# Expert rows summed in memory by an accumulating scatter, with two sums per token, in place of eight stored pair rows

## The edit

The scatter adds its rows in memory to one of two [512, 1024] sums, `sum_dram[0]` for even blocks and `sum_dram[1]` for odd ones, addressed by the token alone. So that two additions to one row never run at once, each scatter first waits until the last one of its own sum has landed, that of two blocks before. Both sums are zeroed by two DMAs (2 MB each, in pieces of 1 KB) that SyncE issues between two weight loads of the attention stage. Behind the last scatter 4 MB are read in eight loads instead of 16 MB in twelve; VectorE adds the two sums at full width, TensorE has no part in it, and ScalarE takes one sum of squares per tile of 128 tokens instead of two. VectorE forms the sum of tile n+1 ahead of the norm of tile n. The place of a row among its token's eight isn't computed any more: the table for the index products has two columns of three terms instead of three.

```diff
@@ -124,7 +123,7 @@
     dil_dram = nc.dram_tensor("dil_dram", [2, S, 264], F32, kind="Internal").ap()
     mod2_dram = nc.dram_tensor("mod2_dram", [2, D], F32, kind="Internal").ap()
     xn_dram = nc.dram_tensor("xn_dram", [S, D], F32, kind="Internal").ap()
-    pair_dram = nc.dram_tensor("pair_dram", [S * TOPK, D], F32, kind="Internal").ap()
+    sum_dram = [nc.dram_tensor(f"sum_dram_{a}", [S, D], F32, kind="Internal").ap() for a in range(2)]
 
     with ExitStack() as ctx:
         def sb(name, shape, dt=F32):
...
@@ -211,7 +210,7 @@
         rows_h = [rounded(f"rows_h_{i}", C_HTS + 2048 * i, 1024).rearrange("p (k s) -> p k s", k=KD) for i in range(2)]
         rows_l = [rounded(f"rows_l_{i}", C_HTS + 2048 * i + 1024, 1024).rearrange("p (k s) -> p k s", k=KD)
                   for i in range(2)]
-        pairs = [at(8192 * i, 8192).rearrange("p (q d) -> p q d", q=TOPK) for i in range(PBUF)]
+        sums = [at(4096 * a, 4096).rearrange("p (n d) -> p n d", n=NT) for a in range(2)]
         fin = at(C_XG, 4096).rearrange("p (n d) -> p n d", n=NT)
 
 
...
@@ -269,14 +268,13 @@
         selb = at(C_AT, 128).bitcast(BF16).rearrange("p (n e) -> p n e", n=NT)
         wt = at(C_ACT + 1280, 256).rearrange("p (n e) -> p n e", n=NT)
         wsum = sb("wsum", [P, NT])
-        kth = at(C_OH + 256, 256).rearrange("p (n e) -> p n e", n=NT)
         posm = sb("posm", [P, NT, NE])
-        rhs9 = shared[:, :].bitcast(BF16).rearrange("p (n e c a) -> p n e c a", n=NT, e=NE, c=3)
+        rhs6 = shared[:, 0:768].bitcast(BF16).rearrange("p (n e c a) -> p n e c a", n=NT, e=NE, c=2)
         tri = sb("tri", [P, P], BF16)
         onesb = sb("onesb", [P, P], BF16)
 
         slot_id = at(C_WR + 512, 640).rearrange("p (b s) -> p b s", b=5)
-        info = sb("info", [P, NE + OVF, 3])
+        info = sb("info", [P, NE + OVF, 2])
         idx_t = sb("idx_t", [P, 4, 1], U32)
         idx_r = sb("idx_r", [P, 4, 1], U32)
 
...
@@ -493,6 +491,12 @@
             sp.dma_start(ebias[:], e_bias[0].partition_broadcast(P)).then_inc(s_rows, 16)
             for u in range(WSLOTS, UNITS + GATE_UNITS):
                 w_unit(u)
+                if u == UNITS:
+
+                    sp.wait_ge(pool_c, 12)
+                    for a in range(2):
+                        sp.dma_start(sum_dram[a].rearrange("(p a) (b f) -> p (a b) f", a=NT, b=4),
+                                     bview(zero_row[:], 0, [[0, 4 * NT], [1, 256]])).then_inc(s_zero, 16)
                 if u == DIL_UNIT + 2:
 
                     sp.wait_ge(s_dil, 80)
...
@@ -627,21 +631,10 @@
                 sp.wait_ge(s_wd[k + 1], (NE // RING + 1) * 16)
             sp.wait_ge(s_scatter[0], (NE // RING + 1) * 16)
             for n in range(NT):
-                if n >= PBUF:
-
-                    sp.wait_ge(pe_sum, n - PBUF + 1)
-
-                src = pair_dram[n * P * TOPK:(n + 1) * P * TOPK, :].rearrange("(p q) d -> p q d", q=TOPK)
-                buf, b = pairs[n % PBUF], n % PBUF
-                sp.dma_start(buf[:, :, 512:1024], src[:, :, 512:1024]).then_inc(s_pair[2][b], 16)
-                if n >= PBUF:
-
-                    sp.wait_ge(dve_sum, 2 * (n - PBUF) + 1)
-                for i in range(2):
-                    sp.dma_start(buf[:, 4 * i:4 * i + 4, 0:512],
-                                 src[:, 4 * i:4 * i + 4, 0:512]).then_inc(s_pair[i][b], 16)
+                for a in range(2):
+                    sp.dma_start(sums[a][:, n, :], sum_dram[a][n * P:(n + 1) * P, :]).then_inc(s_sum[a][n], 16)
             for n in range(NT):
-                sp.wait_ge(dve_fin, 2 * n + 2)
+                sp.wait_ge(dve_fin, n + 1)
                 sp.dma_start(out[0, n * P:(n + 1) * P, :], fin[:, n, :]).then_inc(s_out, 16)
             sp.wait_ge(s_out, 16 * NT)
 
...
@@ -716,17 +710,14 @@
                       channel_multiplier=0, allow_small_or_imprecise_dtypes=True).then_inc(pool_c, 1)
 
 
-            pool.memset(rhs9[:, :, :, 0, 2], 0.0).then_inc(pool_c, 1)
+            pool.memset(rhs6[:, :, :, 0, 2], 0.0).then_inc(pool_c, 1)
             for n in range(NT):
-                pool.iota(rhs9[:, n, :, 0, 0], pattern=[[0, NE]], base=0, channel_multiplier=1,
+                pool.iota(rhs6[:, n, :, 0, 0], pattern=[[0, NE]], base=0, channel_multiplier=1,
                           allow_small_or_imprecise_dtypes=True).then_inc(pool_c, 1)
-                pool.iota(rhs9[:, n, :, 1, 0], pattern=[[0, NE]], base=0, channel_multiplier=TOPK,
-                          allow_small_or_imprecise_dtypes=True).then_inc(pool_c, 1)
-                pool.memset(rhs9[:, n, :, 0, 1], 128.0 * n - 1024.0).then_inc(pool_c, 1)
-                pool.memset(rhs9[:, n, :, 1, 1], 1024.0 * n - 8192.0).then_inc(pool_c, 1)
-
-
-            last_token, last_pair = pool.to_reg(S - 1), pool.to_reg(S * TOPK - 1)
+                pool.memset(rhs6[:, n, :, 0, 1], 128.0 * n - 1024.0).then_inc(pool_c, 1)
+
+
+            last_token = pool.to_reg(S - 1)
 
             def gather(n, k):
 
...
@@ -737,12 +728,18 @@
                                         bass.IndirectOffsetOnAxis(ap=idx_t[:, k, :], axis=0),
                                         bounds_check=last_token, oob_is_err=False).then_inc(s_gather[k], 16)
 
-            def scatter(n, k):
+            def scatter_add(n, k, a, before_it, added):
                 pool.wait_ge(act_y, n + 1)
                 pool.wait_ge(dve_y, n + 1)
+
+                if added is None:
+                    pool.wait_ge(s_zero, 32)
+                else:
+                    pool.wait_ge(s_scatter[before_it], added)
                 pool.sem_inc(pool_seq, 1)
-                pool.indirect_dma_start(pair_dram, bass.IndirectOffsetOnAxis(ap=idx_r[:, k, :], axis=0), ysb[k], None,
-                                        bounds_check=last_pair, oob_is_err=False).then_inc(s_scatter[k], 16)
+                pool.indirect_dma_start(sum_dram[a], bass.IndirectOffsetOnAxis(ap=idx_r[:, k, :], axis=0), ysb[k], None,
+                                        bounds_check=last_token, oob_is_err=False,
+                                        compute_op=ALU.add).then_inc(s_scatter[k], 16)
 
             def low_quarter(n, s, b, q):
 
@@ -755,7 +752,8 @@
                     gather(e + AHEAD, (k + AHEAD) % RING)
                 low_quarter(e + 2, (k + 2) % RING, k % 2, QUARTERS - 1)
                 if not isinstance(e, int) or e:
-                    scatter(e - 1, (k - 1) % RING)
+                    scatter_add(e - 1, (k - 1) % RING, (k - 1) % 2, k % RING,
+                                None if isinstance(e, int) and e <= 2 else 16 * (2 * i + k // RING))
 
             for q in range(QUARTERS):
                 low_quarter(0, 0, 0, q)
...
@@ -774,18 +772,21 @@
                     period(i, k)
             for e in range(NE // TURN * TURN, NE):
                 period(e // TURN, e % TURN)
-            scatter(NE - 1, (NE - 1) % RING)
+            scatter_add(NE - 1, (NE - 1) % RING, (NE - 1) % 2, (NE - 3) % RING, 16 * ((NE - 3) // RING + 1))
             passes = pool.value_load(ovlist[0:1, 65:66], min_val=0, max_val=16)
+            with pool.If(passes > 0):
+                pool.wait_ge(s_scatter[2], NE // RING * 16)
+                pool.wait_ge(s_scatter[0], (NE // RING + 1) * 16)
             with pool.If(passes > 1):
                 with pool.Fori(0, passes - 1) as i:
                     for k in range(OVF):
-                        scatter(NE + 2 * i + k, k + 1)
+                        scatter_add(NE + 2 * i + k, k + 1, k, k + 1, i * 16 + NE // RING * 16)
                         gather(NE + 2 * i + 2 + k, k + 1)
                     for k in range(OVF):
                         low_quarter(NE + 2 * i + 2 + k, k + 1, k, QUARTERS - 1)
             with pool.If(passes > 0):
                 for k in range(OVF):
-                    scatter(NE + 2 * (passes - 1) + k, k + 1)
+                    scatter_add(NE + 2 * (passes - 1) + k, k + 1, k, k + 1, passes * 16 + (NE // RING - 1) * 16)
 
 
         @block.scalar
...
@@ -1010,12 +1011,8 @@
                 overflow_pass(passes - 1, False)
 
             for n in range(NT):
-                act.wait_ge(pe_sum, n + 1)
-                act.activation(ysh[:, n, 512:1024], bank[4 + n % 2][:, :], ACT.Square,
-                               accum_out=ss2[:, n:n + 1]).then_inc(act_fss, 1)
-                act.wait_ge(dve_sum, 2 * n + 2)
-                act.activation(ysh[:, n, 0:512], fin[:, n, 0:512], ACT.Square,
-                               accum_out=ss[:, n:n + 1]).then_inc(act_fss, 1)
+                act.wait_ge(dve_sum, n + 1)
+                act.activation(ysh[:, n, :], fin[:, n, :], ACT.Square, accum_out=ss[:, n:n + 1]).then_inc(act_fss, 1)
                 act.wait_ge(dve_fv, n + 1)
                 act.activation(rt[:, n:n + 1], var[:, n:n + 1], ACT.Sqrt).then_inc(act_fsd, 1)
 
...
@@ -1395,16 +1392,11 @@
             link(dve.tensor_scalar(wsum[:], wsum[:], ROUTED / 2, None, ALU.mult))
```

(84 more changed lines are left out.)

## The computation

```python
def routed_experts(h, eidx, ew, we_gate, we_up, we_down):
    ...
    def step(acc, blk):
        tok, wts, e = blk
        y = swiglu(h[tok], we_gate[e], we_up[e], we_down[e]) * wts[:, None]
        return acc.at[tok].add(y), None
    ...

def reference(...):
    ...
    y = moe_ffn(h.reshape(B * S, D), ...)      # shared expert + routed experts
    x = x + gt2 * y.reshape(B, S, D)
    return rmsnorm(x, g_final)
```

## Where the time went without the edit

| | |
|---|---|
| median of 3 runs | 1349.82 us (1347.67 to 1358.2) |
| the profiled execution, its own time | 1348.55 us |
| span of its profile | 1346.8 us |
| TensorE busy over the span | 1247.4 us (93%) |
| VectorE, ScalarE, GpSimd busy | 60%, 41%, 36% |
| DMA: moved, mean rate | 333.72 MB, 248 GB/s |

### Profiler output for the unedited kernel

How to read it: one execution, slowest core, us unless ns; L and a number is a source line. 1 busy time by engine, 2 the same in 40 slices (tenths; PEclk the granted TensorE clock), 3 DMA queues, 4 the chain that set the end, 5 groups by cost and what they waited for, 6 DMA issues and landing times.

```text
span 1346.8 us, 16725 instructions
## 1 busy us (share of the span) xinstructions
PE 1247.4 (93%) x5462; PEld 873.8 (65%) x5463; DVE 805.3 (60%) x1503; ACT 551.6 (41%) x856; POOL 486.5 (36%) x326
## 2 busy tenths in 40 slices
PE   1899999999999998888999999999999999999856
PEld 1777787877775445455676777677677767767522
DVE  8536501432453345769877777777777777777327
ACT  3332223433331013034556555555665555566211
POOL 1334443224551003113454454445445444444200
PEclk9799999999999999899999999999999999999878
DMA  9767533023117231347899998999999999999278
GB/s 356 237 219 235 179 94 94 17 62 113 50 30 289 104 146 48 126 164 292 301 374 355 348 359 330 344 353 341 345 365 352 378 371 380 361 374 356 103 259 306
DMA packets 118096, 333.72 MB, mean 248 GB/s; under 512 B 18691, under 2 KB 67362, under 8 KB 89250
## 3 DMA queue, kind: packets, MB, share of 16 engines
q1 hardware_dynamic: 97936, 299.48, 60.4%
q0 software_dynamic: 19008, 33.60, 6.6%
q10 hardware_dynamic: 1106, 0.05, 0.0%
HBM read 328.82 MB, written 39.90 MB: 274 GB/s over the span
## 4 chain that ended last, share of the span: by engine, by line
PE 63%; DVE 7%; DMA 2%; POOL 1%; ACT 1%; issue 1%; SPq 0%; DVEq 0%; POOLq 0%; ACTq 0%
PE bank L2013 26%; PE bank L2033 17%; PE bank L1999 4%; PE bank L1911 4%; PE bank L1716 2%; PE bank L1874 2%; DMA arena<-pair_dram 2%; PE bank L1922 1%; PE bank L1938 1%; PE bank L2021 1%; PE bank L1828 1%; PE bank L1877 1%; DVE arena L1554 1%; POOL w_lo L673 1%; DVE gu_lo L1499 1%
## 5 line engine op out<-in xcount | busy, mean ns | idle before, releaser
L929 ACT CAST gu_hi<-arena 128x1024 fp32r<-128x1024 f32 x264 | 263.1, 1051 | 0.0
L2033 PE MATMUL bank<-arena 128*128 128x512 f32 x528 | 243.3, 604 | 12.7 <-DVE arena L1511 12.7
L1499 DVE TENSOR_TENSOR gu_lo<-arena,gu_hi 128x1024 fp32r<-128x1024 f32 x195 | 232.8, 1222 | 0.3
L736 POOL DMA_INDIRECT arena<-xn_dram,idx_t x66 | 82.5, 1251 | 387.5 <-DVE idx_t L1486 350.8
L673 POOL TENSOR_TENSOR gu_lo<-arena,gu_hi 128x1024 fp32r<-128x1024 f32 x69 | 171.8, 2493 | 132.9 <-ACT gu_hi L929 131.2
L2013 PE MATMUL bank<-gu_hi,rows_h 128*128 128x512 f32 x528 | 212.0, 401 | 1.4 <-DVE arena L1454 1.4
L2013 PE MATMUL bank<-gu_hi,rows_l 128*128 128x512 f32 x528 | 206.6, 391 | 0.0
L2013 PE MATMUL bank<-gu_lo,rows_h 128*128 128x512 f32 x528 | 205.8, 390 | 0.0
L673 POOL TENSOR_TENSOR w_lo<-arena,w_hi 128x1024 fp32r<-128x1024 f32 x46 | 119.7, 2605 | 224.1 <-ACT w_hi L820 224.1
L2033 PEld LDWEIGHTS bank<-arena 128*128 128x128 f32 x528 | 97.0, 194 | 111.8 <-issue 98.2
L1716 PE MATMUL bank<-h_hi,w_hi 128*128 128x512 f32 x368 | 148.6, 404 | 2.9 <-POOL w_lo L673 2.7
(11 more groups left out here) (278 smaller groups left out, 1672.4 us busy)
## 6 DMA issues: line engine op xcount, KB each, us to landing
arena<-in_we_gate SPq DMA_DIRECT2D x66, 1024.0 KB, 7.1
arena<-in_we_up SPq DMA_DIRECT2D x66, 1024.0 KB, 10.2
arena<-in_we_down SPq DMA_DIRECT2D x66, 1024.0 KB, 9.3
arena<-in_w_ada SPq DMA_DIRECT2D x24, 1024.0 KB, 7.4
arena<-in_w_in SPq DMA_DIRECT2D x46, 512.0 KB, 4.2
arena<-pair_dram SPq DMA_DIRECT2D x4, 2048.0 KB, 17.2
arena<-pair_dram SPq DMA_DIRECT2D x8, 1024.0 KB, 15.3
arena<-in_w_o SPq DMA_DIRECT2D x1, 4096.0 KB, 15.8
```

The source lines that it names most:

```text
L736: pool.indirect_dma_start(xg[k], None, xn_dram, bass.IndirectOffsetOnAxis(ap=idx_t[:, k, :], axis=0), bounds_check=last_token, oob_is_err= ...
L929: act.copy(quarters(gu_hi[b])[:, :, q], quarters(gu_full[s])[:, :, q]).then_inc(act_ehi, 1)
L1499: return dve.tensor_tensor(quarters(gu_lo[s])[:, :, q], quarters(gu_full[s])[:, :, q], quarters(gu_hi[b])[:, :, q].bitcast(F32), ALU.subtract)
L2033: mm = pe.matmul(bank[4 + i][:, :], aT[b][:, j, :], wd[s][:, j, 512 * i:512 * i + 512], start=(j == 0), stop=(j == 1))
```

## On the chip

New time over old: 1.025, so slower.

The changed kernel takes 1384.01 us (median of 4 runs, 1382.55 to 1390.81) against 1350.06 us for the kernel before: a ratio of 1.025, 95% interval 1.0212 to 1.0287. The prediction was 1334 us, between 1318 and 1360. The profiled execution took 1384.7 us, with a span of 1382.9 us against 1346.8.

The account below looks back on a forecast made before the run. Matmuls on TensorE were taken to bound the expert blocks, with transfers close behind. 1349.8 - 24.5 (end) - 1.5 (routing tables) + 8 (blocks) + 2 (last scatter's landing) = 1334 us, between 1318 and 1360.

Parts of the forecast that it names:

- 8 us more in the expert blocks: Expert blocks: scatters waiting for earlier ones and additions reading what they add to were put at 8 us in all.
- the slack: Expert blocks: a few per cent of DMA time free over 667 us, set against 45 us of new reads.
- the price of an addition: Scatters in the expert blocks: additions also read 4096 rows of 4 KB, 16.8 MB or 45 us at 369 GB/s.
- The forecast of the other side: Expert blocks: transfers become the bound, the whole 45 us come on top, 1371 us; slower by over 1% given 0.20.
- The waits between scatters: Expert blocks: waiting for the scatter issued 20.5 us earlier is enough for the median landing, not for the slowest.
- The zeroing: Attention stage: zeroing the sums falls where DMA is mostly idle; no time was counted for it.
- The end: After the last scatter: first load to span's end takes 34 us, 24.5 less; the last scatter's landing adds 2 us.
- The shorter tables: Routing, ahead of the scatters: shorter routing tables save about 1.5 us.

## Review

### Why the prediction was wrong

The prediction expected 22.5 us less behind the last scatter, 1.5 us less for shorter routing tables and 8 us more in the expert blocks; the kernel became 34 us slower.

**The main cause.** The additions in memory cost 52 us in the expert blocks, which grew from 667.0 to 719.2 us, 10.26 to 11.06 us a block. A 4 KB packet that adds mostly occupies a DMA engine for 327 ns, one that only moves for 159; over a block gathers and scatters took 1.34 us of all 16 DMA engines before and 2.12 after. The DMA engines had next to no room for it: their share between 700 and 1200 us is 0.94 before and 0.94 after, and TensorE fell from 500 to 471 busy us in that stretch. It waits, by way of ScalarE's casts, for the up weights, which land 17.3 us after issue instead of 10.2. Against 1384.01 us for the changed kernel, with the addition alone taken out, waits and all else kept, it took 1334.04 us; with the addition kept and half of each expert's down weights not loaded, 1337.08 us; with the addition for every second block, 1357.53 us.

**The step that failed: the slack.** The prediction read a DMA share of 97% between 1100 and 1200 us as "a few per cent of DMA time free", set that against 45 us of new transfers, and let 8 us through. Of the additions' 51 to 56 us 52 came through. By that way of counting the changed kernel needs 10.43 us of all 16 engines a block (8.31 for loads, 2.12 for gathers and scatters), only 0.17 us more than the 10.26 us that a block took, 11 us in 66 blocks; the blocks took 11.06 us each. In the very stretch of the 97% the changed kernel has 96%. So the 6% that stand idle couldn't be used, and they are idle in the kernel that the transfers bound as well. A stage can be close to level on two engines: with half of the down weights gone from the kernel before, its DMA share fell to 0.84 and its time stayed (1351.79 us), so TensorE was the limit there; with half of the additions 24.7 of 52.2 us stayed, which by a straight line leaves some 3 us of slack (an estimate). Why the engines stop at 0.94 isn't shown. SyncE still waits for TensorE to free a weight buffer before it issues gate and up loads (55 times, 283.2 us between 640 and 1260 us, against 59 and 302.9 before), so a ring of more than three buffers might have used some of the rest; no run has one.

**A smaller miss: the price of an addition.** The prediction took the rows' bytes once more at 369 GB/s, 45 us. By the DMA share it is 0.78 us a block, 51 us; by the packets of the whole kernel it is 55.7 us, of which the step from 159 to 327 ns makes 43. That step fits an added row that is read as well as written, but no counter shows the reading: HBM reads fell from 328.82 to 316.24 MB, just the 12.58 MB less that are read back at the end. The Trainium skill, "Collectives: The Full Stack", section "The bandwidth ceiling: the fold count and why AG ≠ RS ≠ AR", explains the halved rate of a reduce-scatter against an all-gather by its two source reads, not by the arithmetic, with a measured ratio of 1.93. The ratio of the packets here, 327 to 159, is 2.06 and close to it; that the second read is the reason here too, no run shows.

**The forecast of the other side was the right mechanism.** The prediction named transfers taking over as the bound of the blocks, with the whole 45 us on top, and 1371 us. That is what happened, at 52 us, and the blocks began 8.9 us later on top. A slowdown of over 1% was given 0.20.

**The waits between scatters: right that they would mostly hold, and they cost nothing.** A scatter waits for the one two blocks back, issued 22 us earlier at the new pace; scatters landed 3.7 to 15.3 us after issue. With the plain scatter behind the same waits the blocks took 665.2 us, against 667.0 before the change.

**The zeroing: wrong.** It was put into a stage in which DMA is mostly idle, and taken as free. But the 4 MB stand in SyncE's queue ahead of the token mixers' weight loads. TensorE lost 5.4 busy us between 200 and 300 us (90.67 instead of 96.04), its granted clock there was 0.95 instead of 0.98, and the store of the stage behind was issued 7.1 us later. With the zeroing issued behind the last of those loads TensorE was back at 96.21 us and the kernel took 1379.3 instead of 1384.0 us. An idle average share says nothing of the one load that stands behind.

**The end: right.** Forecast were 24.5 us less from the first load on and 2 us more for the last scatter's landing. From the first load to the end of the span it is now 31.6 instead of 58.5 us, 26.9 less; from the last scatter's start to that load 4.7 instead of 2.8 us. Together 25.0 us less, for a forecast of 22.5.

**The shorter tables: wrong, but small.** 1.5 us were counted for them. From the first store of the normalised rows to the first scatter it takes 135.5 us in both kernels (482.96 to 618.5, 491.86 to 627.4), and 135.7 to 135.9 us in the four variants of the changed kernel. So no gain shows. TensorE works on the shared expert meanwhile, which may be why; that wasn't tested.

**What else was tried.** The scatter instruction on GpSimd has grown from 1010 to 1851 ns, and a VectorE comparison near it from 703 to 1474 ns in the mean, which in sum is about as long as the loss. Neither is the cause. With one more comparison of 683 ns in every block of the kernel before, the time was 1351.3 us, 0.2% above it. And the scatter instruction doesn't lengthen the comparison: with half of the down weights left out of the changed kernel, 40 comparisons ran beside it for over 0.5 us and took 684 ns. The long ones are those that begin while GpSimd's subtraction ahead of the scatter still runs: 47 of 56 in the changed kernel, 1 of 59 with the addition taken out, so the meeting goes with the late weights.

### What to carry to other kernels

Before transfers are moved from a stage of their own into a stage that another engine bounds, take the DMA time per period there (share times period, by queue), not the share alone, and don't count the last per cent of a share as free: here transfers bound a stage at 0.94. A run with some transfers left out shows which engine is the limit, and one with half of the new work shows the slack. An addition made by the DMA cost about two moves of the same bytes here, 327 against 159 ns. Saving 12.6 MB of reading at the end gave 25 us, adding 16.8 MB worth of additions in the full stage took 52. Where DMA time was to spare the change paid: with half of the down weights left out of both kernels it took 1337.08 instead of 1351.79 us. A bulk transfer that nobody waits for still delayed the loads queued behind it: issue it where no load follows soon.

### What the runs showed of the hardware that was not expected

- An accumulating scatter of float32 rows of 4 KB mostly took a DMA engine 327 ns per packet, a plain one 159 ns. Neither the bytes moved (33.62 MB in the software queue against 33.60) nor the HBM reads (316.24 MB with additions and with plain scatters to the same sums) show the extra reading, only the share does (10.5% against 6.6% of the span).
- The same scatter kept GpSimd for 1851 ns instead of 1010 (medians), and for 1590 ns in the run with half of the down weights; what makes the difference of the last two isn't shown.
- A VectorE comparison of 128x512 elements took 0.68 us beside GpSimd's scatter instruction. Where it began while a GpSimd subtraction of 128x1024 float32 elements was still running, it took the rest of that subtraction and 0.55 us more, 1.73 us in most blocks of the changed kernel and up to 2.83 us.
